# Two router tiles of each trunk turned in 32x32 blocks by VectorE instead of whole by TensorE, with another order of logits and output projections

## The chip, the cores and the metric

One Trainium2 chip, one of its cores. The metric is the device time of one execution in microseconds; the comparison is with the kernel before on the same chip. Engines are called TensorE (PE, with PEld for its weight loads), VectorE (DVE), ScalarE (ACT), GpSimd (POOL) and SyncE (SP).

## The reference

Two sequences of 512 tokens of width 1024 go through one layer of an encoder trunk and a final RMSNorm:

```python
def trunk(x, ...):
    u = rmsnorm(h, norm_mix_g)
    h = h + neighbourhood_attention(u, na_w_qkv, na_rpb, na_w_o)   # 16 heads of 64, window of 8 x 16 in a grid of 8 x 64
    u = rmsnorm(h, norm_ffn_g)
    h = h + expert_choice_ffn(u, router_w, moe_w_gate, moe_w_up, moe_w_down)
    return rmsnorm(h, final_norm_g)

def expert_choice_ffn(h, router_w, w_gate, w_up, w_down):
    aff = softmax(einsum('nd,de->ne', h, router_w))        # 512 tokens, 16 experts
    gate, idx = top_k(aff.T, 64)                           # each expert takes its 64 best tokens
    xs = h[idx]
    out = (silu(xs @ w_gate) * (xs @ w_up)) @ w_down * gate   # 1024 -> 2048 -> 1024
    ...                                                    # added to the tokens' rows
```

All inputs and outputs are float32.

## The kernel before

Each engine has its own program, an in-order list written out by hand, and they meet at semaphores. The two sequences are two trunks, b = 0 and 1. The attention of a trunk has four groups of four heads (`first_group` to `last_group`). Each float32 product of the trunks is made of three, of a high and a rest part of each operand: ScalarE casts the high part (`high`, `next_high`), VectorE subtracts (`rest_pair`, `split_x`). After the trunks come the 16 experts, first e = 0 for the first trunk's rows with whole float32 weights (`early_gate_up`, `early_third`), then a loop.

The change is at the end of `last_group`. There TensorE makes the output projection of the last two heads in eight jobs o0 to o7, each one half (512 columns) of one of four tiles of 128 tokens. A job goes to a bank of PSUM, and VectorE adds it to `xh`, the rows of h (`add_out`). The banks are shared by all jobs of the attention, as the lists of jobs say:

```python
O_JOBS = [(f"o{n}", b) for n, b in enumerate((5, 0, 1, 5, 0, 1, 5, 0))]
QK_JOBS = [("q0", 5), ("k0", 0), ("q1", 1), ("k1", 5)]
```

`full[bank]` counts the jobs that TensorE finished in a bank, `free[bank]` the jobs that were read out of it. A job is opened by `open_job`, which waits until `free[bank]` has reached the number of all jobs before it in that bank; `wait_copied` waits for one job's read.

The router of the experts needs each tile of `xh` turned (columns of the model on the partitions). `turn_h(b, i)` does that with 8 transposes of 128x128 on TensorE into two banks (2 and 3, or 6 and 7), ScalarE copies the first bank to `rt[i % 2]`, VectorE the second (`copy_h`). `quarter_logits(b, i)` multiplies with the router's weights in 16 small products, into four quadrants of bank 4; ScalarE copies that (`copy_part`), and `logits(b, i)` adds the quadrants with a last product. `h_squares` (ScalarE, `square` at line 916) sums the squares of a tile for the RMSNorm; `root`, `exp_logits` and `scale_h` follow once all tiles are done, the softmax of the logits is VectorE's. In trunk 0 ScalarE and VectorE also split the next trunk's x there (`split_x`, two halves of four chunks), and TensorE starts the next trunk's first queries, the job q0. In trunk 1 TensorE turns the rows that are known for expert 0 (`turn_early_rows`) and goes on to `early_gate_up`, while VectorE picks the second trunk's tokens; GpSimd gathers them and `first_rows` turns them.

The probabilities of attention are turned in another way in the first three groups: VectorE transposes 32x32 blocks within their partitions (`turn_blocks_pt`, line 1525), and 16 copies of 32x256 carry blocks between quadrants of partitions (`block_of`), some of them by ScalarE (`move_pt`, line 950), the others by GpSimd (line 746), which waits for each of its copies before the next. `SCALAR_MOVES` says how many are ScalarE's.

GpSimd's queue has nothing between the early rows' work and the stores of `xh` to memory (`store_rows`, line 734).

## Time and profile before

| | us |
|---|---|
| median of 3 runs | 1509.99 |
| lowest, highest | 1509.66, 1510.95 |
| the profiled execution | 1510.41 |
| its span, first to last instruction | 1508.3 |
| TensorE's mean granted clock | 0.999 |

The span is what the views of the trace cover, the time of an execution has some 2 us around it. Times in the rows are microseconds from the span's start, unless marked ns. In a row of a timeline "x8" stands for eight instructions of one kind behind one another, and the length is from the first's start to the last's end. A matmul is pipelined: it is shown with some 0.39 us, but the next one starts 0.23 after it. What stands in brackets is the engine's idle time before the instruction, and what ended it.

### The profile page before, as it was taken

What the parts mean: (1) busy time and instruction counts of PE and PEld (TensorE: products, weight loads), DVE (VectorE), ACT (ScalarE), POOL (GpSimd) and SP (SyncE); (2) the same over time, 40 slices, a digit from 0 to 9 for tenths busy, and PEclk for the clock granted to TensorE, in tenths of its full rate; (3) what the DMA queues carried; (4) which work ended last, traced back from release to release, by engine and by line L of the source; (5) the groups of instructions that cost most, each with busy time, mean ns of one, the idle gap of its engine ahead of it and who ended that gap; (6) DMA issues with size and microseconds to landing.
All of it is one profiled execution on the core that took longest, in us unless ns stands there. A gap on an engine that the chain in (4) does not pass through costs nothing.

```text
span 1508.3 us, 21957 instructions
## 1 busy us (share of the span) xinstructions
PE 1495.5 (99%) x7514; PEld 1211.8 (80%) x7514; DVE 1334.2 (88%) x1415; ACT 1287.2 (85%) x1613; POOL 431.4 (29%) x352
## 2 busy tenths in 40 slices
PE   9999999999999999999999999999999999999997
PEld 8888888888854887888888888888888888888876
DVE  7776887787865999999999999999999999999988
ACT  6787766676553799999999999999999999999997
POOL 0433203232223223232342423224232332520103
PEclk9999999999999999999999999999999999999999
DMA  9625457325576999999999999999999999999998
GB/s 348 214 71 182 147 168 265 98 83 172 205 263 216 413 420 394 413 402 395 411 400 406 391 403 404 405 402 400 408 393 399 406 401 404 395 414 380 391 394 346
DMA packets 156023, 498.57 MB, mean 331 GB/s; under 512 B 11008, under 2 KB 36736, under 8 KB 155968
## 3 DMA queue, kind: packets, MB, share of 16 engines
q1 hardware_dynamic: 144624, 461.54, 78.1%
q0 software_dynamic: 10048, 34.22, 7.5%
q10 hardware_dynamic: 1296, 2.10, 0.4%
q8 instruction: 32, 0.52, 0.1%
q14 instruction: 23, 0.19, 0.0%
HBM read 473.70 MB, written 20.97 MB: 328 GB/s over the span
## 4 chain that ended last, share of the span: by engine, by line
PE 87%; ACT 6%; DVE 2%; issue 2%; SPq 1%; DMA 1%; POOLq 0%; ACTq 0%; DVEq 0%
PE ps L2124 75%; PE ps L2173 3%; ACT w_high L1286 3%; PE ps L2442 2%; PE ps L2180 2%; PE ps L2290 1%; PE ps L2224 1%; ACT arena L950 1%; ACT arena L1257 1%; DVE w_rest L1437 1%; DMA raw<-w_qkv 1%; PE ps L2724 0%; PE ps L2438 0%; PE ps L2460 0%; SPq L525 0%
## 5 line engine op out<-in xcount | busy, mean ns | idle before, releaser
L1437 DVE TENSOR_TENSOR w_rest<-raw,w_high 128x2048 fp32r<-128x2048 f32 x212 | 479.2, 2290 | 36.7 <-ACT w_high L1286 25.4
L1286 ACT CAST w_high<-raw 128x2048 fp32r<-128x2048 f32 x184 | 352.7, 1918 | 16.6 <-PE ps L2124 13.8
L2124 PE MATMUL ps<-w_high,xt_high 128*128 128x512 f32 x984 | 305.1, 390 | 0.8 <-DVE w_rest L1437 0.8
L2124 PE MATMUL ps<-w_rest,xt_high 128*128 128x512 f32 x984 | 304.3, 389 | 0.0
L2124 PE MATMUL ps<-w_high,xt_rest 128*128 128x512 f32 x984 | 304.3, 389 | 0.0
L2124 PEld LDWEIGHTS ps<-w_high,xt_high 128*128 128x128 f32 x984 | 184.2, 188 | 41.6 <-DVE w_rest L1437 2.4
L1437 DVE TENSOR_TENSOR w_rest<-early,w_high 128x2048 fp32r<-128x2048 f32 x90 | 204.4, 2286 | 13.1 <-ACT w_high L1286 13.1
L2124 PEld LDWEIGHTS ps<-w_high,xt_rest 128*128 128x128 f32 x984 | 184.8, 188 | 38.5
L2124 PEld LDWEIGHTS ps<-w_rest,xt_high 128*128 128x128 f32 x984 | 184.7, 188 | 38.3
L1437 DVE TENSOR_TENSOR w_rest<-raw_more,w_high 128x2048 fp32r<-128x2048 f32 x92 | 206.0, 2274 | 4.7 <-ACT w_high L1286 4.6
L1257 ACT COPY arena<-arena 32x256 f32<-32x256 f32 x464 | 188.0, 405 | 10.7
L870 POOL DMA_INDIRECT h_rows<-xh,rows x15 | 109.8, 7320 | 303.2 <-ACT xh L1268 303.2
L1286 ACT CAST w_high<-early 128x2048 fp32r<-128x2048 f32 x90 | 172.5, 1918 | 9.9 <-PE ps L2124 8.0
L1286 ACT CAST w_high<-raw_more 128x2048 fp32r<-128x2048 f32 x92 | 176.1, 1916 | 2.9 <-PE ps L2124 1.9
L827 POOL DMA_INDIRECT xh<-u_rows,aff x60 | 137.5, 2291 | 78.0 <-DVE v L1941 50.0
L746 POOL COPY arena<-arena 32x256 f32<-32x256 f32 x182 | 91.8, 504 | 189.5 <-DVE arena L1525 179.2
L2124 PE MATMUL ps<-ut_high,w_high 128*128 128x512 f32 x240 | 95.5, 398 | 0.1
L2124 PE MATMUL ps<-ut_rest,w_high 128*128 128x512 f32 x240 | 93.6, 390 | 0.0
L2124 PE MATMUL ps<-ut_high,w_rest 128*128 128x512 f32 x240 | 93.5, 390 | 0.0
L861 POOL TENSOR_TENSOR xh<-xh,grow 128x1024 f32<-128x1024 f32 x15 | 36.2, 2414 | 197.7 <-DVE w_rest L1437 192.2
L938 ACT ACTIVATE arena<-arena,nmx 128x256 f32<-128x256 f32 x128 | 63.6, 501 | 31.6 <-DVE nmx L1515 31.0
L950 ACT COPY arena<-arena 32x256 f32<-32x256 f32 x202 | 82.0, 406 | 9.4 <-DVE arena L1525 4.4
(323 smaller groups left out, 2467.8 us busy)
## 6 DMA issues: line engine op xcount, KB each, us to landing
raw<-w_down SPq DMA_DIRECT2D x64, 1024.0 KB, 8.5
raw<-w_gate SPq DMA_DIRECT2D x62, 1024.0 KB, 7.8
raw<-w_up SPq DMA_DIRECT2D x62, 1024.0 KB, 9.5
raw_more<-w_down SPq DMA_DIRECT2D x32, 1024.0 KB
early<-w_down SPq DMA_DIRECT2D x32, 1024.0 KB, 8.0
raw_more<-w_gate SPq DMA_DIRECT2D x31, 1024.0 KB
raw_more<-w_up SPq DMA_DIRECT2D x31, 1024.0 KB
early<-w_gate SPq DMA_DIRECT2D x31, 1024.0 KB, 9.3
```

Of the source, the lines that this page charges most:

```text
L746: nc.gpsimd.tensor_copy(*block_of(n, half)).then_inc(pt_carried, 1)
L827: pool.indirect_dma_start(xg[:, t * SPAN:(t + 1) * SPAN], None, u_pieces, at).then_inc(gathered, 16)
L861: nc.gpsimd.tensor_tensor(tokens, tokens, weights, ALU.mult).then_inc(rows_scaled, 1)
L870: pool.indirect_dma_start(h_dram, bass.IndirectOffsetOnAxis(ap=rows[:, e:e + 1], axis=0), ys, None, compute_op=ALU.add).then_inc(scattered ...
L938: nc.scalar.activation(scores[hh % 2][:, i, :], scores[hh % 2][:, i, :], ACT.Exp, bias=nmx[:, hh % 2, i:i + 1], accum_out=psum_row[:, hh % ...
L950: nc.scalar.copy(*block_of(n, half)).then_inc(pt_moved, 1)
L1257: nc.scalar.copy(to_chunks[columns, :, tokens], from_blocks[tokens, :, columns]).then_inc(turn_step[h], 1)
L1286: nc.scalar.copy(w_high[:, i % SLOTS, :], src).then_inc(high_done, 1)
L1437: nc.vector.tensor_tensor(w_rest[:, j, :], src, w_high[:, j, :].bitcast(F32), ALU.subtract).then_inc(rest_done, 1)
L2124: done = nc.tensor.matmul(out, lhs, rhs, start=start and part == 0, stop=stop and part == 2)
L2173: nc.tensor.matmul(out[i], tokens[:, at], w_high[:, j:j + SHARED, kc * GC:(kc + 1) * GC], start=kc == 0 and tokens is ut_high, stop=False)
L2180: last = nc.tensor.matmul(out[i], ut_high[:, at], w_rest[:, j:j + SHARED, kc * GC:(kc + 1) * GC], start=False, stop=kc == KC - 1)
```

## The change

Tiles 0 and 1 of each trunk are no longer turned by TensorE. VectorE transposes the 32x32 blocks of the tile into `arena` (`turn_blocks_h`), then 16 copies of 32x256 carry them to `rt[i]` (`tile_block_of`): the first 6 (tile 0) or 8 (tile 1) by ScalarE, the others by GpSimd. `rt_dve` now counts VectorE's transposes too, `rt_act` ScalarE's single moves, and `pt_carried` GpSimd's. Tiles 2 and 3 are turned as before, without the wait for the copies of tiles 0 and 1.

TensorE's order is another: o3 to o6 follow one another. Then come two of eight steps of q0 (trunk 0) or the early rows (trunk 1), quarter logits 0, the turn of tile 2, o7, logits 0, quarter 1, the turn of tile 3, logits 1, quarter 2, then two more steps of q0 (trunk 0) or the first two early products (trunk 1), logits 2, quarter 3, in trunk 0 the last four steps of q0, and logits 3. VectorE and ScalarE follow suit.

```diff
--- before.py
+++ after.py
@@ -133,7 +133,23 @@
 
 def pool_moves(n):
 
-    return sum(map(by_blocks, range(n))) * MOVES - scalar_moves(n)
+    return sum(map(by_blocks, range(n))) * MOVES - scalar_moves(n) + n // HEADS * pool_tile_moves(len(TILE_SCALAR_MOVES))
+
+
+def pool_tile_moves(i):
+
+    return i * MOVES - sum(TILE_SCALAR_MOVES[:i])
+
+
+def scalar_tiles(b, i):
+
+    whole, turned = sum(TILE_SCALAR_MOVES), TILES - len(TILE_SCALAR_MOVES)
+    return b * (whole + turned) + sum(TILE_SCALAR_MOVES[:i]) + max(i - len(TILE_SCALAR_MOVES), 0)
+
+
+def tiles_turned(b, i):
+
+    return b * (TILES - len(TILE_SCALAR_MOVES)) + i - len(TILE_SCALAR_MOVES)
 
 
 def jobs_before(b, g, bank):
@@ -185,6 +201,7 @@
 TABLE_BANKS = ((4, 4), (6, 4))
 ROW_BANKS = (4, 6)
 SCALAR_MOVES = {(0, 0): (8, 8), (0, 1): (8, 8), (1, 0): (8, 11), (1, 1): (8, 8), (2, 0): (8, 8), (2, 1): (8, 10)}
+TILE_SCALAR_MOVES = (6, 8)
 
 
 def encoder_kernel(nc, x, x_t, g_mix, g_ffn_col, g_ffn, g_fin, w_qkv, bias, w_o, router_w, w_gate, w_up, w_down, identity, y):
@@ -514,6 +531,13 @@
             queries, keys = slice(a * QUARTER, (a + 1) * QUARTER), slice(c * QUARTER, (c + 1) * QUARTER)
             return (arena[keys, (TILES - 1) * tile, a * WIN:(a + 1) * WIN], arena[queries, 1 + tile, c * WIN:(c + 1) * WIN])
 
+        def tile_block_of(n, i):
+
+            a, c = n % QUARTERS, n // QUARTERS
+            tokens, dims = slice(a * QUARTER, (a + 1) * QUARTER), slice(c * QUARTER, (c + 1) * QUARTER)
+            return (rt[i][dims, :].rearrange("p (k a y) -> p a k y", a=QUARTERS, y=QUARTER)[:, a],
+                    arena[tokens, 2 * i, c * WIN:(c + 1) * WIN].rearrange("p (k y) -> p k y", y=QUARTER))
+
 
         @block.sync
         def _(sp):
@@ -765,6 +789,15 @@
                         shift_v(b, g)
                         shift_v(b, g + 1)
 
+            def move_tile(b, i):
+
+                at = pool_moves(HEADS * (b + 1) - GROUP) + pool_tile_moves(i)
+                pool.wait_ge(rt_dve, TILES * b + i + 1)
+                for n in range(TILE_SCALAR_MOVES[i], MOVES):
+                    nc.gpsimd.tensor_copy(*tile_block_of(n, i)).then_inc(pt_carried, 1)
+                    at += 1
+                    pool.wait_ge(pt_carried, at)
+
             nc.gpsimd.memset(v[:, 0, 0:P], 0.0).then_inc(zeros_done, 1)
             nc.gpsimd.memset(ones_of[0], 1.0).then_inc(zeros_done, 1)
             nc.gpsimd.memset(eps[:, :], EPS).then_inc(eps_done, 1)
@@ -807,6 +840,8 @@
                         on, of = slice(a * QUARTER, (a + 1) * QUARTER), slice(a * SPAN, (a + 1) * SPAN)
                         pool.dma_start(piece_g[on, :], g_ffn[:, of].broadcast_to([QUARTER, SPAN])).then_inc(grow_in, 16)
 
+                for i in range(len(TILE_SCALAR_MOVES)):
+                    move_tile(b, i)
                 for k in full:
                     pool.wait_ge(free[k], jobs_before(b + 1, None, k))
                 for i in range(TILES):
@@ -1015,8 +1050,14 @@
                     act.wait_ge(ssq_h, TILES * b + i)
                 square(TRUNKS + b, xh, i, squares_junk, ssq_h)
 
+            def move_tile(b, i):
+
+                act.wait_ge(rt_dve, TILES * b + i + 1)
+                for n in range(TILE_SCALAR_MOVES[i]):
+                    nc.scalar.copy(*tile_block_of(n, i)).then_inc(rt_act, 1)
+
             def copy_h(b, i):
-                act.wait_ge(rt_mm, 2 * (TILES * b + i) + 1)
+                act.wait_ge(rt_mm, 2 * tiles_turned(b, i) + 1)
                 nc.scalar.copy(rt[i % 2][:, 0:BANK], bank(ROUTER_BANKS[i % 2])).then_inc(rt_act, 1)
 
             def copy_part(b, i):
@@ -1183,15 +1224,17 @@
                 if b + 1 < TRUNKS:
                     k_made(b, GROUPS - 1)
                     split_x(0)
-                copy_h(b, 0)
+                move_tile(b, 0)
                 h_squares(b, 0)
-                for i in range(1, TILES - 1):
-                    copy_part(b, i - 1)
-                    copy_h(b, i)
-                    h_squares(b, i)
-                    if i == 1 and b + 1 == TRUNKS:
-                        act.wait_ge(early_mm, 1)
-                        nc.scalar.copy(early_xt, bank(EARLY_BANK)).then_inc(early_xt_done, 1)
+                move_tile(b, 1)
+                h_squares(b, 1)
+                if b + 1 == TRUNKS:
+                    act.wait_ge(early_mm, 1)
+                    nc.scalar.copy(early_xt, bank(EARLY_BANK)).then_inc(early_xt_done, 1)
+                copy_part(b, 0)
+                copy_h(b, 2)
+                h_squares(b, 2)
+                copy_part(b, 1)
                 if b + 1 < TRUNKS:
                     copy_h(b, TILES - 1)
                     copy_part(b, TILES - 2)
@@ -1575,8 +1618,14 @@
                 dve.wait_ge(rstd_mm, b + 1)
                 nc.vector.tensor_copy(rstd_t, bank(RSTD_BANKS[b])).then_inc(rstd_t_done, 1)
 
+            def turn_blocks_h(b, i):
+
+                for n in range(2 * i, 2 * i + 2):
+                    wait_copied(dve, b, GROUPS - 1, f"o{n}")
+                nc.vector.transpose(arena[:, 2 * i, :], xh[:, i, :].rearrange("p (k c j) -> p c k j", k=KC, c=QUARTERS)).then_inc(rt_dve, 1)
+
             def copy_h(b, i):
-                dve.wait_ge(rt_mm, 2 * (TILES * b + i) + 2)
+                dve.wait_ge(rt_mm, 2 * tiles_turned(b, i) + 2)
                 nc.vector.tensor_copy(rt[i % 2][:, BANK:2 * BANK], bank(ROUTER_BANKS[i % 2] + 1)).then_inc(rt_dve, 1)
 
             def first_rest(slot, part, parts, ready, count, done):
@@ -1767,13 +1816,14 @@
                 if b + 1 < TRUNKS:
                     copy_rstd(b + 1)
                 add_out(b, g, "o", 0, 3)
+                turn_blocks_h(b, 0)
                 if b + 1 < TRUNKS:
                     split_x(b + 1, 0, 2)
-                copy_h(b, 0)
-                add_out(b, g, "o", 3, 5)
+                add_out(b, g, "o", 3, 4)
+                turn_blocks_h(b, 1)
+                add_out(b, g, "o", 4, 5)
                 if b + 1 < TRUNKS:
                     rest_pair(b, "v", GROUPS)
-                copy_h(b, 1)
                 add_out(b, g, "o", 5, 7)
                 if b + 1 < TRUNKS:
                     split_x(b + 1, 2, KC // 2)
@@ -2379,26 +2429,26 @@
                     spread_rstd(b + 1)
                 pe.wait_ge(ot_done, 2 * (GROUPS * b + g + 1))
                 project_out(b, g, "o", 0, 3, o, (1,))
-                turn_h(b, 0)
                 project_out(b, g, "o", 3, 5, o)
-                quarter_logits(b, 0)
                 if b + 1 < TRUNKS:
                     pe.wait_ge(rstd_t_done, b + 2)
-                turn_h(b, 1)
-                project_out(b, g, "o", 5, 6, o)
-                logits(b, 0)
-                project_out(b, g, "o", 6, 7, o)
+                project_out(b, g, "o", 5, 7, o)
                 if b + 1 == TRUNKS:
                     turn_early_rows(b)
+                else:
+                    project_t(b + 1, None, "q0", pair_number(b + 1, "q", 0), 0, 2)
+                quarter_logits(b, 0)
+                turn_h(b, 2)
+                project_out(b, g, "o", 7, 8, o)
+                logits(b, 0)
                 quarter_logits(b, 1)
-                turn_h(b, 2)
-                turn_h(b, 3, (0,))
-                project_out(b, g, "o", 7, 8, o)
+                turn_h(b, 3)
                 logits(b, 1)
                 quarter_logits(b, 2)
-                turn_h(b, 3, (1,))
                 if b + 1 < TRUNKS:
-                    project_t(b + 1, None, "q0", pair_number(b + 1, "q", 0), 0, KC // 2)
+                    project_t(b + 1, None, "q0", pair_number(b + 1, "q", 0), 2, KC // 2)
+                else:
+                    first_early_gate_up(b)
                 logits(b, 2)
                 quarter_logits(b, 3)
                 if b + 1 < TRUNKS:
@@ -2450,12 +2500,17 @@
                     last = whole_gate_up(early_xt, kc, n, slice(CAP, P), slice(0, CAP), kc == 0, kc == KC - 1)
                 return last
 
+            def first_early_gate_up(b):
+
+                pe.wait_ge(early_xt_done, 1)
+                wait_copied(pe, b, GROUPS - 1, "o6")
+                wait_copied(pe, b, GROUPS - 1, "o7")
+                early_gate_up(0, (0,))
+
             def turn_h(b, i, halves=(0, 1)):
 
                 for half in halves:
                     wait_copied(pe, b, GROUPS - 1, f"o{2 * i + half}")
-                    if i >= 2:
-                        pe.wait_ge((rt_act, rt_dve)[half], TILES * b + i - 1)
                     for kc in range(half * KC // 2, (half + 1) * KC // 2):
                         last = nc.tensor.transpose(bank(ROUTER_BANKS[i % 2], 2)[:, kc * P:(kc + 1) * P], xh[:, i, kc * P:(kc + 1) * P],
                                                    ident[:, :])
@@ -2464,7 +2519,9 @@
             def quarter_logits(b, i):
 
                 pe.wait_ge(rw_done, 3)
-                pe.wait_ge(rt_act, TILES * b + i + 1)
+                pe.wait_ge(rt_act, scalar_tiles(b, i + 1))
+                if i < len(TILE_SCALAR_MOVES):
+                    pe.wait_ge(pt_carried, pool_moves(HEADS * (b + 1) - GROUP) + pool_tile_moves(i + 1))
                 for step in range(KC // QUARTERS):
                     if step:
                         pe.wait_ge(rt_dve, TILES * b + i + 1)
@@ -2544,10 +2601,7 @@
                     before_groups(b + 1)
 
 
-            pe.wait_ge(early_xt_done, 1)
-            wait_copied(pe, TRUNKS - 1, GROUPS - 1, "o6")
-            wait_copied(pe, TRUNKS - 1, GROUPS - 1, "o7")
-            early_gate_up(0)
+            early_gate_up(0, (1,))
             early_gate_up(1, (0,))
             turn_lists(1)
             early_gate_up(1, (1,))
```

## Rows read from the trace of the kernel before

**Rows 1.** The page, its parts 1 and 5
```profile
PE 1495.5 (99%) x7514; PEld 1211.8 (80%) x7514; DVE 1334.2 (88%) x1415; ACT 1287.2 (85%) x1613; POOL 431.4 (29%) x352
...
L1257 ACT COPY arena<-arena 32x256 f32<-32x256 f32 x464 | 188.0, 405 | 10.7
```

**Rows 2.** The timeline of TensorE, end of trunk 0; start, length, what
```profile
208.24 1.04 PE L2460 MATMUL ps<-ident,xh 128*128 128x128 f32 x8
209.03 0.48 PE L2124 MATMUL ps<-w_high,ut_high 128*128 128x512 f32 x1
...
211.96 0.64 PE L2473 MATMUL ps<-v,rw 128*32 128x128 f32 x16
...
224.08 0.29 PE L2480 MATMUL ps<-adder,gv 128*128 128x16 f32 x2
224.29 0.65 PE L2473 MATMUL ps<-arena,rw 128*32 128x128 f32 x16
224.87 0.50 PE L2124 MATMUL ps<-ut_high,w_high 128*128 128x512 f32 x1
...
227.72 0.29 PE L2480 MATMUL ps<-adder,gv 128*128 128x16 f32 x2
...
238.94 1.29 PE L2224 MATMUL ps<-qk 64*128 64x184 f32 x18
```

**Rows 3.** The timeline of VectorE, end of trunk 0
```profile
207.06 2.08 DVE L1557 TENSOR_TENSOR xh<-ps,xh 128x512 f32<-128x512 f32 x3
209.05 1.41 DVE L1592 SCALAR_TENSOR_TENSOR ut_rest<-early,g_col,ut_high 128x512 fp32r<-128x512 f32 x2
...
212.68 2.28 DVE L1437 TENSOR_TENSOR w_rest<-raw,w_high 128x2048 fp32r<-128x2048 f32 x1
...
236.43 1.29 DVE L1605 TENSOR_TENSOR qk<-early,qk 128x512 fp32r<-128x512 f32 x2 [2.12 <-ACT qk L957]
```

**Rows 4.** The timeline of ScalarE, end of trunk 0
```profile
220.99 2.57 ACT L998 ACTIVATE ut_high<-early,g_col 128x512 fp32r<-128x512 f32 x4
```

**Rows 5.** The views of lines 1525 and 746, ns min/median/max
```profile
L1525 DVE STREAM_TRANSPOSE arena<-arena x24: 1203/1245/1247, 41.1 to 380.8; 128x1024 f32<-128x1024 f32 x24
...
L746 POOL COPY arena<-arena x182: 391/398/2515, 42.5 to 384.8; 32x256 f32<-32x256 f32 x182
```

**Rows 6.** Timelines: GpSimd and VectorE in trunk 0, ScalarE in trunk 1
```profile
134.31 10.11 POOL L746 COPY arena<-arena 32x256 f32<-32x256 f32 x16 [17.71 <-DVE arena L1525]
...
137.39 1.69 DVE L1605 TENSOR_TENSOR qk<-early,qk 128x512 fp32r<-128x512 f32 x2
...
349.39 6.85 ACT L950 COPY arena<-arena 32x256 f32<-32x256 f32 x16
```

**Rows 7.** Timelines of TensorE, VectorE and ScalarE, end of trunk 1
```profile
436.89 0.40 PE L2480 MATMUL ps<-adder,gv 128*128 128x16 f32 x2 [0.47 <-ACT gv L1024]
...
420.15 2.06 DVE L1557 TENSOR_TENSOR xh<-ps,xh 128x512 f32<-128x512 f32 x3 [1.62 <-PE ps L2124]
...
421.94 0.59 ACT L1020 COPY v<-ps 128x512 f32<-128x512 f32 x1 [4.15 <-PE ps L2460]
422.43 1.06 ACT L916 ACTIVATE arena<-xh 128x1024 f32<-128x1024 f32 x1
...
433.20 1.28 ACT L1202 ACT_TABLE_LOAD   x1
...
434.98 0.27 ACT L1024 COPY gv<-ps 128x128 f32<-128x128 f32 x1
435.14 1.07 ACT L916 ACTIVATE arena<-xh 128x1024 f32<-128x1024 f32 x1
```

**Rows 8.** The timeline of TensorE where the first rows are turned
```profile
458.77 0.68 PE L2581 MATMUL ps<-ident,xh 64*128 64x64 f32 x8 [0.19 <-DMA xh<-u_rows,first_rows_at]
```

**Rows 9.** Stretches: us, busy of five engines, granted clock, DMA share, GB/s
```profile
1499.00:1500.00 1.00, 0.91 (x5) 0.46 (x3) 0.97 (x3) 1.00 (x2) 0.00 (x0) 1.00 1.02 418
...
1504.00:1505.00 1.00, 0.00 (x0) 0.00 (x0) 0.00 (x0) 0.00 (x0) 0.59 (x1) 0.68 0.00 0
```


## The prediction, made before the changed kernel was run

> **What bounds the kernel now.** I read the page first. TensorE is busy for 1495.5 of 1508.3 us [rows 1]. The reader should take from this that TensorE's stream has next to no holes, so that a microsecond put into it or taken out of it in the trunks arrives at the end, unless another engine becomes later than TensorE. Then I read the timelines of the engines around the end of each trunk, where the diff acts, because "99% busy" says nothing of which wait would end last there. In trunk 0 TensorE goes from the first turn of a router tile at 208.24 to the last logits at 227.72 without a hole worth naming, and starts the next trunk's scores at 238.94 [rows 2]. VectorE adds the output projections from 207.06 on [rows 3]. In trunk 1 the same stretch ends at 436.89 [rows 7]. What follows is two streams of equal length: TensorE's early expert products, and the routing (VectorE, then a gather), which let TensorE turn the first rows at 458.77 after a wait of 0.19 [rows 8].
>
> **What is removed.** Two turns of 8 transposes in each trunk. One takes 0.79 (208.24 to 209.03), with about 0.09 of switching 0.88 [rows 2]; four make 3.5 us of TensorE's stream. Four copies of ScalarE and four of VectorE go too.
>
> **What is added.** Each of the four tiles costs VectorE one 32x32-block transpose, 1.20 to 1.25 us in the 24 cases of the trace [rows 5], 1.17 from start to start. Then 16 copies of 32x256: ScalarE does 6 and 8 of them at 6.85/16 = 0.43 each, GpSimd 10 and 8 at 398 ns, 0.46 from start to start [rows 5, 6]. The new copies write runs of 32 elements instead of a contiguous row. For ScalarE such a copy stands on the page at 405 ns, the same as the other [rows 1]; for GpSimd I take the 398 too, between 391 and the 2515 of a copy that is held up [rows 5]. GpSimd is held up while VectorE works on two SBUF operands: its 16 copies from 134.31 took 10.11 us where 16 x 0.46 are 7.4, and VectorE's pair at 137.39 took 1.69 where it takes 1.29 alone [rows 3, 6]. So the two take turns: each such operation of VectorE gets about 0.2 longer, and lets one GpSimd copy through.
>
> The Trainium skill, page "SBUF — State Buffer", section "🔬 SBUF: two separate sides", calls this an exclusive lock for the length of an instruction. By that rule alone, with nothing let through between two operations of VectorE, GpSimd would stand still for all of that time; this is the third rival.
>
> **Trunk 0, step by step.** The new order puts o3 to o6 directly behind one another on TensorE. Two jobs take 2.93 with one switch (209.03 to 211.96) [rows 2], 1.37 each without. TensorE has them done at 208.24 + 4 x 1.37 = 213.7. Then it starts q0 of the next trunk, and q0 lies in bank 5, which o6 has just filled: `open_job` waits until VectorE has added o6. Before the change the router's work stood in between. VectorE's order up to there is: o2's addition free at 209.05; transpose 1.17; two parts of x split, 1.32 + 0.3 for GpSimd's turns (they take 1.41 in [rows 3]); o3 0.7; transpose 1.17 (behind o3's result); o4 0.6; the rest of v's weights 2.2 + 0.25 [rows 3]; o5 0.6; o6 0.7, so 218.0. TensorE stands from 214.0 (o6 itself waits 0.2 for o3's bank) to 218.1: **a new wait of about 4.1 us** on bank 5. Queued behind it on TensorE are everything of the router and all of the next trunk.
>
> From 218.1: two steps of q0 1.46; quarter logits 0 0.67 with the switch (0.58 from 224.29 to 224.87); turn of tile 2 0.85; o7 1.46; logits 0 0.21 (224.08 to 224.29); quarter 1 0.58; turn of tile 3 0.85; logits 1 0.21; quarter 2 0.58; two steps of q0 1.46; logits 2 0.21; quarter 3 0.58; four steps 2.85 (224.87 to 227.72) [rows 2]. Logits 3 stand at 230.1 instead of 227.72: TensorE is 2.3 us late. GpSimd doesn't add to this: tile 0's ten copies are done at about 217.8 (two during the split, five before the rest of v, one held during it, two behind) for a quarter that starts at 219.7, tile 1's eight at 222.4 for one at 222.8. This cover is thin, 0.4 us.
>
> What is late next: ScalarE's second split of x, which waits for the partial logits of tile 2. It started at 220.99 [rows 4]; now quarter 2 ends at 225.0 and it starts at 225.25, 4.26 later. From there ScalarE and VectorE are one chain without slack (squares, root, the cast of v's weights, the exponential, the four scalings, the casts of q and k) up to VectorE's rests at 236.43 + 1.29 [rows 3], which the scores at 238.94 need. They become 237.72 + 4.26 = 242.0, and TensorE alone would be there at 238.94 + 2.3 = 241.3. So trunk 0 costs **3.1 us**. Bounds: 2.3 if that chain has slack that I don't see, 4.0 if GpSimd is late by 0.9.
>
> **Trunk 1.** There is no q0, no split and no rest of weights, so that VectorE adds o6 in time: o2 is added from 421.5 on [rows 7], so that 422.12 + 1.17 + 0.7 + 1.17 + 3 x 0.6 is 427, TensorE has o6 ready at 426.9 and turns the early rows in between. Here ScalarE sets the pace. It had room between its copies (the square at 422.43 was followed by a wait) [rows 7]; now it runs in one piece from the end of the first transpose, 423.45: 6 moves 2.58, squares 1.15 (422.43 with its accumulator read), 8 moves 3.44, squares 1.15, the early rows' copy 0.5 (421.94 to 422.43), partial logits 0.2, copy of tile 2 0.5, squares 1.15, partial logits 0.2, table load 1.28, copy of tile 3 0.5, partial logits 0.16 (434.98 to 435.14) [rows 7]. The sum is 12.8: the squares of tile 3 start at 436.3 instead of 435.14. Root, last partial logits and last logits hang on them as before, so the routing is **1.15 us** late, and the gather of the first rows with it [rows 8]. TensorE arrives earlier at each step (o7 done near 431.0, the partial logits of tile 0 free at 432.5), so what it saves here, 1.8 us, turns into waits. The early product that is moved ahead of logits 2 (about 0.45) fills such a wait and buys nothing: the gather ends the stage. Bounds: with ScalarE's moves at 0.33 (14 of them, 1.4 less in all) the squares start 0.3 us ahead of before; at GpSimd 1 us later, nothing changes, as its last copy is due at 431.7.
>
> **Sum.** 3.1 + 1.15 = 4.25 on the span of 1508.3, so 1512.5; the profiled execution took 1510.41, 2.1 around its span, so 1514.7. It lies 0.4 above the median of the runs shown, 1509.99, which makes **1514.2**. The likeliest case's own range is 1513.0 to 1516.0.
>
> **Rivals.**
> 1. *The new wait is smaller than the sum says* (VectorE gets to o6 earlier, or the chain into the scores has slack, or ScalarE's moves pack tighter in trunk 1). For it: trunk 1 hangs on a sum of twelve small pieces. With 2.3 and 0, or 3.1 and -0.3: 1512.3 to 1512.8, 1512.0 with both, and down to 1511.2 if VectorE also gains most of a microsecond on the way to o6. Chance 0.19.
> 2. *Faster.* VectorE adds o6 before TensorE wants bank 5, so that the 3.5 us of transposes are taken out of a stream that is 99% busy: 1506.5. It is decided at one place: VectorE must be past o6 at 214.0, and it has 9 us of work from 209.05, where it may have 5. Only if the additions overtook the rest of v's weights would it fit, and the queue is in order. Chance 0.09.
> 3. *GpSimd is late in trunk 0.* If no copy passes while VectorE has its two-operand operations, tile 0 is ready at 220.0 and tile 1 at 223.6; the second split of x moves by 0.9 more: 1515.1, and with strided writes slower than 398 ns up to 1517. Chance 0.12.
> 4. *The clock falls in the wait.* TensorE's last product ended at 1499.9 (0.91 busy in the stretch from 1499), and the granted clock averages 0.68 over the stretch from 1504: it fell about 1504.4, some 4.4 us later [rows 9]; the wait I expect is 4.1. At the lower of the two levels, 1.2 GHz, a product takes twice the time. The work up to the last logits is 12 us at 2.4 GHz, so the price lies between 0 and 12 us, and no row shows how soon the clock comes back: 1515 to 1526. Chance 0.05. The Trainium skill, page "TensorE: Matmul & The Clock Gate", Part 1, says as well that an idle TensorE is put back to 1.2 GHz and that activity releases it; the row above agrees with the first half.
>
> **How the numbers follow.** My forecast has 0.55. 0.2%, 3.0 us, is about what a measurement of this kernel can tell from no change. The forecast lies 1.2 us beyond it, so that part of its own spread (0.05) falls within, with nearly all of rival 1 (0.15); faster is rival 2 and nothing else. Slower is 0.50 + 0.04 + 0.12 + 0.05 = 0.71, the same 0.20, faster 0.09. The range of 8 in 10 takes in the forecast, most of rival 1 and rival 3: 1511.2 to 1517.0.
>
> **What would show it.** In trunk 0: TensorE idle some 4 us in front of the first product of q0, released by VectorE's addition (line 1557 of before), and a smaller hole in front of the scores, released by the rests of q and k. In trunk 1: ScalarE without a gap from the first move to the last squares, small holes of TensorE in front of the logits, released by ScalarE's copies of the partial logits. GpSimd's copies in trunk 0 with two or three long ones, over 0.7 us. The granted clock 1.00 throughout. I am wrong if there is no hole in front of q0, or if the scores of trunk 1 come less than 2 us later than 238.94.

## The result: slower by 4 us, and the profile after

The changed kernel takes 1514.37 us (median of 11 runs, 1513.58 to 1516.2), the kernel before 1510.25 (1509.66 to 1511.16): a ratio of 1.0026, 95% interval [1.0017, 1.0034]. The profiled execution took 1513.75 with a span of 1511.9.

The page of the changed kernel, part 1; it answers to [rows 1]:

```profile
PE 1493.4 (99%) x7482; PEld 1208.8 (80%) x7482; DVE 1336.3 (88%) x1415; ACT 1293.4 (86%) x1637; POOL 449.3 (30%) x388
```

TensorE is busy 2.1 us less (32 transposes fewer, but some products slower), and yet the span is 3.6 longer: the time is in new waits. The view of the waits names them. TensorE of the changed kernel: what it waited for, us in total, times, longest:

```profile
PE ps L2174 <- DVE xh L1600: 3.7, 1, 3.7
PE ps L2537 <- ACT gv L1065: 2.3, 3, 1.1
```

**Trunk 0.** The timeline of TensorE from the last product of o6 on, where [rows 2] have the turns of tiles 0 and 1. This execution is 0.62 us ahead of the profiled one of before when it comes to the changed stretch (the first product behind the 1/rms products starts at 205.47 here and at 206.09 there), so 0.62 is added to its clock times wherever the two are compared; such a time is called aligned. The two products by which it is aligned, here and before:

```profile
205.47 0.47 PE L2174 MATMUL ps<-w_high,ut_high 128*128 128x512 f32 x1
```

```profile
206.09 0.47 PE L2124 MATMUL ps<-w_high,ut_high 128*128 128x512 f32 x1
```

The timeline itself:

```profile
213.01 0.40 PE L2174 MATMUL ps<-w_high,ut_high 128*128 128x512 f32 x1
217.07 0.80 PE L2174 MATMUL ps<-ut_high,w_high 128*128 128x512 f32 x1 [3.66 <-DVE xh L1600]
217.66 0.63 PE L2174 MATMUL ps<-ut_rest,w_high 128*128 128x512 f32 x1
...
219.93 0.68 PE L2530 MATMUL ps<-v,rw 128*32 128x128 f32 x16
...
231.30 0.40 PE L2537 MATMUL ps<-adder,gv 128*128 128x16 f32 x2 [0.57 <-ACT gv L1065]
...
242.66 1.61 PE L2274 MATMUL ps<-qk 64*128 64x184 f32 x24
```

TensorE stands 3.66 us in front of q0, released by VectorE's addition of o6. Then the six products of q0's first two steps take 2.86 (217.07 to 219.93), where six of before took 1.46. The logits of tile 3 wait 0.57 for ScalarE's copy of their partial logits, and the scores start at 243.28 aligned, 4.34 later than the 238.94 of [rows 2]. Why the six products are slow is in the view of stretches (us, busy of TensorE, its weight loads, VectorE, ScalarE and GpSimd, granted clock, DMA share, GB/s):

```profile
213.00:216.00 3.00, 0.41 (x2) 0.00 (x0) 3.00 (x4) 2.85 (x9) 2.88 (x3) 1.00 0.01 3
216.00:217.00 1.00, 0.00 (x0) 0.00 (x0) 1.00 (x3) 0.95 (x3) 0.88 (x3) 0.82 0.39 29
217.00:220.00 3.00, 2.93 (x10) 1.91 (x14) 1.48 (x3) 0.88 (x2) 2.69 (x6) 0.50 0.86 318
220.00:222.00 2.00, 2.00 (x28) 1.72 (x28) 0.33 (x1) 1.03 (x3) 1.31 (x4) 0.98 0.08 33
```

The granted clock fell to its lower level, 1.2 GHz, inside the wait, and was back at 2.4 GHz at about 220.

The timelines of VectorE, ScalarE and GpSimd, in this order, show what the wait is made of and who is in time. They answer to [rows 3], [rows 4] and [rows 6].

```profile
208.43 1.23 DVE L1625 STREAM_TRANSPOSE arena<-xh 128x1024 f32<-128x1024 f32 x1
209.59 1.51 DVE L1641 SCALAR_TENSOR_TENSOR ut_rest<-early,g_col,ut_high 128x512 fp32r<-128x512 f32 x2
...
211.80 1.25 DVE L1625 STREAM_TRANSPOSE arena<-xh 128x1024 f32<-128x1024 f32 x1
212.97 0.65 DVE L1600 TENSOR_TENSOR xh<-ps,xh 128x512 f32<-128x512 f32 x1
213.55 2.27 DVE L1480 TENSOR_TENSOR w_rest<-raw,w_high 128x2048 fp32r<-128x2048 f32 x1
215.74 1.28 DVE L1600 TENSOR_TENSOR xh<-ps,xh 128x512 f32<-128x512 f32 x2
...
241.10 1.29 DVE L1654 TENSOR_TENSOR qk<-early,qk 128x512 fp32r<-128x512 f32 x2 [2.59 <-ACT qk L992]
```

```profile
213.33 3.38 ACT L1057 COPY arena<-arena 32x256 f32<-32x256 f32 x8
...
225.68 2.56 ACT L1033 ACTIVATE ut_high<-early,g_col 128x512 fp32r<-128x512 f32 x4
...
231.01 0.25 ACT L1065 COPY gv<-ps 128x128 f32<-128x128 f32 x1
```

```profile
209.73 7.28 POOL L797 COPY v<-arena 32x256 f32<-32x256 f32 x10 [20.24 <-DVE arena L1625]
217.07 4.43 POOL L797 COPY arena<-arena 32x256 f32<-32x256 f32 x8
```

VectorE has only 0.1 us without work from the first transpose to the addition of o6 (208.43 to 217.02), so it and its order set the start of q0. GpSimd has tile 0 at 217.0 and tile 1 at 221.5, ahead of the quarters that need them. The rests of q and k end at 242.39, and TensorE comes to the scores at 242.66 with its own stream and no wait: its last product before them starts 0.31 earlier (242.35), as in the kernel before (238.63 and 238.94).

**Trunk 1.** The timelines of TensorE and ScalarE, which answer to [rows 7] and [rows 8]:

```profile
435.99 0.39 PE L2537 MATMUL ps<-adder,gv 128*128 128x16 f32 x2 [1.12 <-ACT gv L1065]
...
441.33 0.40 PE L2537 MATMUL ps<-adder,gv 128*128 128x16 f32 x2 [0.62 <-ACT gv L1065]
444.04 0.62 PE L2461 MATMUL ps<-ident,aff 128*64 128x128 f32 x4 [0.45 <-DVE aff L1956]
462.96 0.68 PE L2635 MATMUL ps<-ident,xh 64*128 64x64 f32 x8 [0.29 <-DMA xh<-u_rows,first_rows_at]
```

```profile
427.10 2.56 ACT L1057 COPY v<-arena 32x256 f32<-32x256 f32 x6 [5.59 <-DVE arena L1625]
...
435.20 0.57 ACT L1233 COPY v_off<-ps 128x512 f32<-128x512 f32 x1
...
439.58 1.07 ACT L951 ACTIVATE arena<-xh 128x1024 f32<-128x1024 f32 x1
```

A cast of ScalarE ahead of the changed stretch, here and before:

```profile
420.93 0.59 ACT L1003 CAST ut_high<-ps 128x512 fp32r<-128x512 f32 x1 [2.58 <-PE ps L2340]
```

```profile
417.21 0.59 ACT L968 CAST ut_high<-ps 128x512 fp32r<-128x512 f32 x1 [2.58 <-PE ps L2290]
```

So trunk 1 comes to this stretch 3.72 later than before. The squares of tile 3 are 4.44 later (439.58, before 435.14), so 0.72 of that is trunk 1's own; the first rows are turned 4.19 later (462.96, before 458.77), so of the routing's delay only 0.47 arrives.

**Outside the changed stretches.** The first rows are 4.19 late, the span is 3.6 longer, and this execution took 3.34 longer than the profiled one of before. From the first rows on the trace is 0.6 shorter than before (1048.9, before 1049.5), 0.5 of it behind the last 1/rms of the kernel (from 1506.12 to the end of 1511.9; before from 1502.06 to 1508.3). Around the span an execution of the changed kernel has 1.8 us and one of the kernel before 2.1. All kernels below share the second difference in every execution, and the one behind the last 1/rms in every profile. Why is open; the kernel before has only one profile.

### The profile page after: what moved, and what is told of

Same layout as the page of the kernel before. It is cut to its first block, busy times and chain, and to the rows that moved or that the text cites. A ratio compares the mean times of both kernels' runs of the same rounds, so it can differ in the third digit from the quotient of the medians.

```text
span 1511.9 us, 21954 instructions
## 1 busy us (share of the span) xinstructions
PE 1493.4 (99%) x7482; PEld 1208.8 (80%) x7482; DVE 1336.3 (88%) x1415; ACT 1293.4 (86%) x1637; POOL 449.3 (30%) x388
## 4 chain that ended last, share of the span: by engine, by line
PE 87%; ACT 6%; DVE 3%; issue 2%; DMA 1%; SPq 0%; POOLq 0%; ACTq 0%; DVEq 0%
PE ps L2174 75%; PE ps L2223 4%; ACT w_high L1329 2%; PE ps L2230 2%; PE ps L2492 2%; PE ps L2274 1%; PE ps L2340 1%; ACT arena L985 1%; DVE w_rest L1480 1%; ACT arena L1300 1%; DMA raw<-w_qkv 0%; PE ps L2778 0%; PE ps L2488 0%; ACT arena L951 0%; DVE xh L1600 0%
```

## Experiments

Eleven runs of eight kernels. "First rows" is the start of the turn of the first rows of the experts, counted from the first memset of the trace: 458.52 before, 462.71 after. From there to the end of the trace all kernels take 1048.9 to 1049.5 us (1049.5 is the kernel before alone), but for the one execution of experiment 6 in which the clock falls there.

**1. The wait filled.** To keep TensorE's clock up without touching the wait:

```
                 else:
+                    for _ in range(14):
+                        nc.tensor.matmul(bank(IDLE_BANK)[:, (TILES - 1) * P:TILES * P], ident[:, :], ident[:, :], start=True, stop=True)
                     project_t(b + 1, None, "q0", pair_number(b + 1, "q", 0), 0, 2)
```

> The changed kernel with 14 products of the identity by itself put on TensorE ahead of q0 in trunk 0 (into a bank that is overwritten later; they take about 0.23 us each, 3.2 in all, inside a wait of 3.66). Theory A, that the clock fell in the wait and made the six products of q0 behind it take 2.86 us instead of 1.46: the granted clock stays 1.00, the first product of q0 starts as late as in the changed kernel, the six take 1.4 to 1.5 us, and everything behind comes 1.3 us earlier: about 2.8 us above the kernel before, 1512.9. Theory B, that the clock is without influence and the six products were slow for another reason (their operands, VectorE's or GpSimd's accesses): the time stays 4 us above before, 1514.2. Theory C, that ScalarE's chain from the second split of x is what the scores wait for: less than half of the 1.3 us arrives, 1513.6 to 1514.2.

Measured: 1512.68 us, ratio 1.0014 [1.0005, 1.0023]; first rows 461.46, 1.25 earlier than after. The timeline of TensorE and two stretches of this kernel (each of the 14 products is counted as two):

```profile
213.45 3.29 PE L2440 MATMUL ps<-ident 128*128 128x128 f32 x28
217.27 0.50 PE L2174 MATMUL ps<-ut_high,w_high 128*128 128x512 f32 x1 [0.54 <-DVE xh L1600]
...
218.86 0.64 PE L2532 MATMUL ps<-v,rw 128*32 128x128 f32 x16
...
241.52 1.61 PE L2274 MATMUL ps<-qk 64*128 64x184 f32 x24
```

```profile
216.00:217.00 1.00, 0.73 (x7) 0.54 (x5) 1.00 (x3) 0.93 (x4) 0.88 (x3) 1.00 0.00 0
217.00:220.00 3.00, 2.73 (x27) 1.99 (x28) 1.68 (x3) 1.35 (x3) 2.69 (x6) 1.00 0.87 313
```

q0 can't start earlier, as VectorE sets that, but the clock stays at 1.00 and the six products take 1.59 instead of 2.86. Idle products, whose results nobody reads, gave back some 1.3 us in the trace and 1.7 in the medians (2.0 if each median is taken against that of the kernel before beside it, 1510.60 here). Theory A is borne out, with the time a little under its 1512.9. This shows that part of the loss was the clock. It also isolates the rest of trunk 0: aligned by 0.42 (205.67 here, 206.09 before) the scores stand at 241.94, 3.0 later than before, and ScalarE's second split (224.58 here) at 225.00.

**2. VectorE's rest of v behind the additions of o5 and o6.** This takes 2.27 us of VectorE's work out of the wait.

```
                 add_out(b, g, "o", 4, 5)
+                add_out(b, g, "o", 5, 7)
                 if b + 1 < TRUNKS:
                     rest_pair(b, "v", GROUPS)
-                add_out(b, g, "o", 5, 7)
```

> The changed kernel with VectorE's rest of v's weights (2.2 us) put behind the additions of o5 and o6 in trunk 0. Theory A, the wait on bank 5 and the clock that falls in it are what trunk 0 pays: the wait in front of q0 shrinks from 3.66 to about 1.5 us, the clock stays 1.00 (another 1.3 us), GpSimd's ten copies of tile 0 end about 2 us earlier as well; sum 3.5 us less than the changed kernel, 0.6 above before, about 1510.7. Theory B, that the work added for VectorE, ScalarE and GpSimd is the price and its order only moves the wait (the rest of v's weights, GpSimd's copies of tile 1 that it now holds up, then end the stage): not over 1.5 us less, 1512.7 or more.

Measured: 1512.62, ratio 1.0015 [1.0006, 1.0024]; first rows 462.62, in the profiled execution only 0.1 earlier than after. The timeline of TensorE and a stretch:

```profile
215.24 0.50 PE L2174 MATMUL ps<-ut_high,w_high 128*128 128x512 f32 x1 [1.46 <-DVE xh L1600]
...
221.82 0.65 PE L2530 MATMUL ps<-arena,rw 128*32 128x128 f32 x16 [1.79 <-POOL arena L797]
```

```profile
222.50:225.50 3.00, 3.00 (x27) 2.55 (x27) 0.69 (x1) 0.85 (x2) 1.59 (x4) 0.51 0.76 206
```

The wait for bank 5 shrank to 1.46, as it should. Then the moved instruction held up GpSimd's copies of tile 1 instead of tile 0, and TensorE waited 1.79 for them; and with two holes the clock fell all the same, this time behind the second. This is what Theory B named, the copies of tile 1 that the moved instruction holds up, and the time is within 0.1 us of its 1512.7. Theory A, which forecast 1510.7 and a clock of 1.00, is refuted: the wait that was taken away had a second one behind it.

**3. The same with both holes filled:** 5 idle products ahead of q0, 8 ahead of quarter 1.

```
+                    for _ in range(5):
+                        nc.tensor.matmul(bank(IDLE_BANK)[:, (TILES - 1) * P:TILES * P], ident[:, :], ident[:, :], start=True, stop=True)
                     project_t(b + 1, None, "q0", pair_number(b + 1, "q", 0), 0, 2)
...
+                if b + 1 < TRUNKS:
+                    for _ in range(8):
+                        nc.tensor.matmul(bank(1)[:, 0:P], ident[:, :], ident[:, :], start=True, stop=True)
                 quarter_logits(b, 1)
```

> The kernel rest_behind_o6 with TensorE's two waits of trunk 0 filled with products of the identity by itself: 5 in front of q0 (the wait was 1.46 us), 8 in front of quarter logits 1 (1.79 us). Theory A, that the clock fell because of these two waits though each is under 2 us, and cost some 1.3 us behind the second one: the clock stays 1.00, the turn of tile 3 takes 0.85 us to the next instruction instead of 1.65, and the time is 1.1 to 1.4 us under rest_behind_o6, about 0.7 above before, 1511.3. Theory B, that the clock falls for another reason at this place: no difference to rest_behind_o6, 2.0 above before.

Measured: 1512.21, ratio 1.0010 [1.0001, 1.0019], clock 1.00 in the whole stretch; first rows 461.47, 1.15 earlier than in experiment 2. The medians are only 0.4 apart, where 1.1 to 1.4 were expected. The eleven times of experiment 2 fall in two groups, six of 1512.1 to 1512.6 and five of 1513.2 to 1514.4, and its profile is one of the upper group (1513.57); with the holes filled the highest is 1513.02. That fits a clock which falls in some executions of experiment 2 and not in others, but it isn't shown: only one of them was profiled, and two of the upper five (1513.2 and 1513.5) have a mean granted clock of 0.999, no lower than most of the lower group.

**4. Trunk 0 alone and trunk 1 alone.** A switch per trunk chooses the new routing or that of before (order on TensorE, ScalarE and VectorE, GpSimd's copies, the counts of the semaphores). It stands at (True, False) for trunk 0 alone and at (False, True) for trunk 1 alone:

```
+BY_BLOCKS = (True, False)
...
-                for i in range(len(TILE_SCALAR_MOVES)):
+                for i in range(len(TILE_SCALAR_MOVES) if BY_BLOCKS[b] else 0):
                     move_tile(b, i)
```

> The change made in trunk 0 alone; trunk 1 as in the kernel before. Theory A (trunk 0 pays all but some half microsecond): 3.7 to 4.3 us above before, 1513.7 to 1514.3. The prediction's own split, 3.1 and 1.15: 1513.1. A theory that trunk 1's router, whose wait ends in the gather, carries most of it: under 1512.

> The change made in trunk 1 alone; trunk 0 as in the kernel before. Theory A: the squares of tile 3 start about 0.7 us later than in the kernel before, but the lists are turned with no wait for TensorE (0.35 before), so 0.4 to 0.5 us above before, 1510.5. The prediction's own value: 1.15 above, 1511.2. A theory that trunk 1 carries most: over 1512.

Measured: trunk 0 alone 1514.45 (median of 8), ratio 1.0026 [1.0015, 1.0036], first rows 4.07 later than before; trunk 1 alone 1509.80, ratio 0.9994 [0.9985, 1.0003], first rows 0.41 later. So trunk 0 carries all of the loss that the times can show. For trunk 0 Theory A is right. For trunk 1 it has the delay of the first rows right and the time 0.7 too high: the median is 0.8 below that of the kernel before beside it (1510.60), within what the measurement can tell. Trunk 1's 0.41 stands in the trace; in the time it is covered by what the changed kernels take less outside these stretches, 0.5 us behind the last 1/rms and 0.3 around the span.

**5. Is it ScalarE that sets trunk 1's pace?** The squares of tiles 0 and 1 of trunk 1 are taken over 32 of 1024 columns, so the router's 1/rms of these tokens, and with it the output, isn't the reference's.

```
+                if b and i < 2:
+                    c = TRUNKS + b
+                    nc.scalar.activation(squares_junk[:, 0:QUARTER], xh[:, i, 0:QUARTER], ACT.Square,
+                                         accum_out=ssq[:, TILES * c + i:TILES * c + i + 1]).then_inc(ssq_h, 1)
+                    return
                 square(TRUNKS + b, xh, i, squares_junk, ssq_h)
```

> The changed kernel; in trunk 1 ScalarE's squares of tiles 0 and 1 are summed over 32 of 1024 columns only, so the sums of squares and what hangs on them are not the reference's. Each takes some 0.2 us instead of 1.15. Theory A, that ScalarE, running in one piece, sets the pace of trunk 1: the squares of tile 3 start 1.6 to 1.9 us earlier, TensorE's wait in front of logits 0 (1.12) goes, the first rows are turned 1.4 to 1.7 us earlier; 2.4 to 2.8 above before, 1512.8. Theory B, that GpSimd's copies of tile 1 (done at 435.3, the quarter of tile 1 at 436.3) or TensorE decide: not over 0.8 us of it arrives at the squares of tile 3.

Measured: 1513.14, ratio 1.0018 [1.0009, 1.0027]; first rows 461.72, 1.0 earlier than after (1.4 to 1.7 expected). ScalarE's stretch from its first move (427.43) to the squares of tile 3 (438.70) takes 11.27 instead of 12.48, 1.2 less, between what Theory A (1.6 to 1.9) and Theory B (at most 0.8) allow. The waits of TensorE in this kernel:

```profile
PE ps L2542 <- ACT gv L1070: 1.0, 2, 0.6
...
PE ps L2535 <- POOL arena L797: 0.5, 1, 0.5
```

In both kernels 0.6 of the waits for ScalarE is trunk 0's. Trunk 1's part falls from 1.7 to 0.4, so ScalarE did set the pace, but only 1.2 of the 1.7 us arrives at its squares; 0.5 of wait for GpSimd's copies of tile 1 is new, next in line.

**6. An order that hides the added work.** In trunk 0, o7 goes ahead of q0, and q0's eight steps are spread in pairs between the router's pieces; VectorE adds o3 and o4, turns tile 1, adds o5 to o7 and takes the rest of v last; ScalarE takes the second split of x ahead of the squares. Of the diff, TensorE's order:

```
+                    project_out(b, g, "o", 5, 8, o)
+                    q0(0, 2)
+                    quarter_logits(b, 0)
+                    turn_h(b, 2)
+                    q0(2, 4)
+                    logits(b, 0)
+                    quarter_logits(b, 1)
+                    turn_h(b, 3)
+                    logits(b, 1)
+                    quarter_logits(b, 2)
+                    q0(4, 6)
+                    logits(b, 2)
+                    quarter_logits(b, 3)
+                    q0(6, KC)
```

> The changed kernel with another order in trunk 0: TensorE makes o3 to o7 and then q0 in pieces between the quarters; VectorE adds o3 and o4, transposes tile 1, adds o5 to o7, and does the rest of v's weights last; ScalarE splits the second half of x ahead of its copies of tile 2, with the squares behind. Theory A (the waits on bank 5 and on GpSimd and the fallen clock are all that trunk 0 pays, and the transposes that TensorE is spared are 1.76 us): TensorE has no wait over 0.5 us before the last logits, the clock stays 1.00, trunk 0 comes to 0.4 us faster to 0.8 us slower than before, since ScalarE's chain into the scores gets at most 0.9 us of slack; 1510.0 to 1511.0. Theory B, that the added work of ScalarE (4.9 us net of its two copies) is too much for the stretch in any order: 1.5 us or more above before, 1512 or more.

Measured: 1510.62 (1509.87 to 1513.06), ratio 1.0000 [0.9991, 1.0009]. The timeline of TensorE in trunk 0, its waits and the scores, and two stretches of the profiled execution, which is the slowest of its eleven:

```profile
220.57 0.64 PE L2549 MATMUL ps<-arena,rw 128*32 128x128 f32 x16 [1.08 <-POOL arena L797]
227.80 0.40 PE L2556 MATMUL ps<-adder,gv 128*128 128x16 f32 x2 [0.95 <-ACT gv L1065]
239.14 1.61 PE L2285 MATMUL ps<-qk 64*128 64x184 f32 x24
```

```profile
212.00:222.00 10.00, 8.92 (x74) 6.91 (x74) 8.43 (x12) 8.42 (x19) 8.84 (x18) 1.00 0.02 5
...
462.00:465.00 3.00, 3.00 (x10) 0.82 (x8) 2.96 (x3) 1.10 (x2) 0.00 (x0) 0.50 0.87 333
```

The wait for bank 5 is gone, the clock holds through trunk 0, and the change's 4 us are back in the median. In the trace the scores are at 239.73 aligned (by 0.59), 0.8 later than before, at the end of Theory A's range; its "no wait over 0.5 us" was missed. But the 3.5 us of transposes taken off TensorE don't show as a gain: TensorE waits 1.08 for GpSimd's copies of tile 1 and 0.95 for ScalarE's copy of the last partial logits instead. No kernel of the study beats the one before by more than the measurement can tell; the new routing in trunk 1 alone comes nearest (0.8 and 0.6 below it in experiments 4 and 7). (The clock of this one execution fell once later, between 461 and 462, when TensorE was at work again behind a wait of 1.56 for the gather that ended at 460.68; ten others end at 1509.9 to 1511.1.)

**7. The early product back behind the last logits,** with the new routing in trunk 1 alone, beside the kernel of experiment 4 once more.

```
                     if b + 1 < TRUNKS:
                         project_t(b + 1, None, "q0", pair_number(b + 1, "q", 0), 2, KC // 2)
-                    else:
-                        first_early_gate_up(b)
...
-            if not BY_BLOCKS[TRUNKS - 1]:
-                first_early_gate_up(TRUNKS - 1)
+            first_early_gate_up(TRUNKS - 1)
```

> The new routing in trunk 1 alone (trunk 0 as before), but the first early product stays behind the last logits, as before the change. Theory A (the product that was moved ahead gives back about 0.35 us, because it ended the stretch between the last logits and the turn of the lists): TensorE turns the lists 0.3 to 0.45 us later than with the product moved, the first rows come at 459.2 to 459.4 us where the run with the product moved had 458.93, and the time is 0.3 to 0.5 us above it. Theory B (as the prediction said, it fills a wait and buys nothing, the gather ends the stage): first rows within 0.1 us of the run with the product moved, and the same time.

> The same kernel as trunk1_alone, once more, on the chip of the run beside it, for a comparison of the two. Theory A: 0.3 to 0.5 us below the run with the late product, 1509.6 to 1510.4 us. Theory B: equal to it within 0.2 us.

Measured: late product 1511.78 (1509.43 to 1513.21), ratio 1.0006 [0.9997, 1.0015]; moved product 1509.71 (1509.26 to 1510.85), ratio 0.9995 [0.9986, 1.0004]. The medians are 2.1 apart, more than either theory said, while in the profiles (of executions of 1510.02 and 1510.46 us) the first rows stand at 459.10 with the late product and 459.45 with the moved one. Counted from the last logits, the way to the first rows is 21.8 us with the late product and 21.6 with the moved one. The lists are turned 3.05 behind the last logits with the late product and 2.71 with the moved one, as Theory A said, but little of it reaches the first rows. So the profiles alone would have said that the product is worth 0.2 us at most. But the eleven times of the late product fall in two groups, 1509.4 to 1510.4 and 1511.8 to 1513.2, and the profile was of the lower. The same kernel was profiled again for the upper one.

> One more profiled execution of trunk1_late_product, whose eleven times fell in two groups, five of 1509.4 to 1510.4 us and six of 1511.8 to 1513.2, while its profile is one of the lower group. Theory A (the clock falls at a wait for the gather in the higher group, as it did once with o7_first near 462 to 465 us): in an execution above 1511.5 us the granted clock is near 0.5 for some 3 us in the stretch of the first rows, behind a wait for the first gathered rows of 1 us or more, and the loss lies between the first rows and the table products. Theory B (a wait on a store or a weight load, the clock at 1.00): the loss lies elsewhere, at full clock.

> The same once more, so that at least one of the two is likely to be of the higher group; the same two theories with the same numbers.

Measured: 1511.69 and 1513.81, both of the upper group, first rows at 460.73 and 462.82. Stretches of this one kernel, first in the execution of 1510.02 us, then the second stretch alone in that of 1511.69, then both in that of 1513.81:

```profile
434.00:438.00 4.00, 2.32 (x42) 1.70 (x42) 1.39 (x6) 3.88 (x8) 0.49 (x1) 1.00 0.98 284
438.00:444.00 6.00, 6.00 (x30) 2.05 (x31) 4.33 (x18) 4.80 (x7) 1.05 (x2) 1.00 1.03 416
```

```profile
438.00:444.00 6.00, 6.00 (x24) 1.94 (x22) 2.77 (x12) 3.11 (x5) 0.52 (x1) 0.72 1.03 420
```

```profile
434.00:438.00 4.00, 2.32 (x42) 1.73 (x40) 1.12 (x4) 3.86 (x10) 0.81 (x2) 0.95 1.02 310
438.00:444.00 6.00, 6.00 (x16) 1.85 (x17) 2.05 (x11) 2.43 (x3) 0.52 (x1) 0.50 1.02 409
```

The granted clock of the second stretch is 1.00, 0.72 and 0.50, and the time goes with it. And the kernel with the moved product, over the stretch in which the late one was busy for 2.32 of 4 us:

```profile
434.00:438.00 4.00, 3.43 (x47) 2.02 (x45) 0.93 (x3) 3.88 (x10) 1.05 (x3) 1.00 1.01 311
```

Theory A had the right cause at the wrong place: the clock falls not at the gather but behind the small holes in front of the logits (2.8 us in three waits for ScalarE's partial logits), and the early products after them run at 1.2 GHz for a part of the stretch or for all of it, so that the first rows come 1.6 and 3.7 us later. In the execution of 1510.02 it held behind the same holes. The product between the holes keeps the clock up: in two series of eleven with the moved product no run is above 1510.9, in eleven with the late one six are.

## Why the prediction came out, point by point

The time forecast, 1514.2, lies within 0.2 us of the measured median, and the mechanism that was to carry it, a wait for bank 5 in front of q0, is there and is what costs the time. But two terms of the sum were off in opposite directions: trunk 0 cost 4.34 in the trace, forecast 3.1; trunk 1 cost 0.47, forecast 1.15. Their sum, 4.8, less the 0.62 by which this execution was ahead from the start, is the 4.19 by which the first rows are late. That the medians are 4.12 apart is no second proof of this: every changed kernel takes some 0.9 us less outside the changed stretches, which wasn't forecast, and the profiled execution is 0.6 below its kernel's median. So the size is in part luck: the clock, which was forecast not to fall, cost about what trunk 1 and the rest of the kernel gave back.

- *The wait on bank 5.* Forecast TensorE idle from 214.0 to 218.1, 4.1 us, released by VectorE's addition; measured 3.66, and q0 at 217.69 aligned. Each piece of VectorE's sum (transpose, split, rest of v, additions) is in its timeline in the forecast order. Right, 0.4 too long: VectorE has its pieces packed tighter.
- *"The granted clock 1.00 throughout."* This step failed. It was rival 4, with a chance of 0.05 and a price between 0 and 12 us. [rows 9] show a clock that held for some 4.4 us behind TensorE's last product, and the prediction took that single instance for a bound that the wait of 4.1 would stay below. It fell inside a wait of 3.66. The price was at the low end, 1.3 us in the traces (experiment 1), since the clock came back after 3.4 us. The profiled execution is the third fastest of eleven, with a mean granted clock of 0.997; the slowest, 1516.2, has 0.996, so the price can be higher than the traces show.
- *Trunk 0 without the clock.* Experiment 1 isolates it: scores 3.0 later against a forecast of 3.1, the second split of x at 225.00 aligned against 225.25.
- *What is late next.* This step failed in its place, though not in its size. The chain of ScalarE and VectorE into the scores is as late as forecast plus the clock: rests done at 243.01 aligned, forecast 242.0. But the hole in front of the scores, released by the rests of q and k, isn't there, with the wait filled neither. ScalarE's chain reaches TensorE earlier, at logits 3, which need ScalarE's copy of their partial logits behind the split, a table load, the squares and the root: TensorE waits 0.57 there (0.62 with the wait filled). This copy in the kernel before:

```profile
226.32 0.25 ACT L1024 COPY gv<-ps 128x128 f32<-128x128 f32 x1
```

With the forecast's 4.26 it ends at 230.83, where the prediction let logits 3 start at 230.1. The slack there was 1.15 (226.57 to 227.72), in front of the scores 1.22 (237.72 to 238.94): two nearly equal slacks made the forecast of 3.1 come out at the wrong wait. So "TensorE alone would be there at 241.3" was too early; it came at 243.28. The clock is 1.4 of these 2.0 and the wait 0.57; q0's start, 0.4 earlier than forecast, and small pieces cancel.
- *GpSimd.* Ten copies done at 217.6 aligned (forecast 217.8), eight at 222.1 (forecast 222.4), both in time. Rival 3 didn't happen. One copy of 2.37 us spans VectorE's rest of v (2.27), and the first two, under the split of x, took 0.83 and 0.75; the other seven took 0.40. The rule of the Trainium skill weighed there, page "SBUF — State Buffer", section "🔬 SBUF: two separate sides", a lock for the length of an instruction, is borne out by the first of these numbers; between the two instructions of the split, one copy was let through, at a price of 0.1 for VectorE (1.51, before 1.41).
- *Trunk 1, ScalarE sets the pace, 1.15.* ScalarE does run in one piece, and experiment 5 shows that it sets the pace. The squares of tile 3 were late by 0.72. From the first move to these squares ScalarE took 12.5 us (427.10 to 439.58), forecast 12.8: three squares with their reads took 1.06 each and not 1.15.
- *"The early product that is moved ahead buys nothing."* This step failed twice. At full clock the lists no longer wait for TensorE to be through with a product, and 0.2 us of the routing's delay are given back (21.6 instead of 21.8 from the last logits to the first rows). And it keeps the clock up: without it the median is 2.1 us higher in the kernel that has the new routing in trunk 1 alone (experiment 7). The prediction looked at what a filler does to the order of work, and not at what it does to TensorE's clock.
- *Rival 2, faster.* It needed VectorE past o6 at 214.0. It wasn't, and even with an order of work that takes this wait away (experiment 6) the gain doesn't come, as TensorE then waits for the copies.

## What to carry to other kernels

When transposes are taken off a TensorE that is 99% busy, what they separated moves together: look which bank the next job wants, and what stands between its last writer and the engine that empties it. Price a hole in TensorE's stream not only by its length but by the clock behind it, and give work that may be put anywhere to the places where there are holes: a filler whose own time buys 0.2 us was worth 2 in the median. When the times of a kernel fall in two groups, one profile shows one of them; profile again until both have been seen.

## What the runs showed of the hardware

The granted clock falls sooner than [rows 9] had suggested: inside an idle time of 3.66 us, behind two holes of 1.46 and 1.79 with products between, behind waits that sum to 2.8 us in front of small products, and once some 1.0 us after TensorE had gone back to work behind a wait of 1.56. It doesn't do so in every execution of the same kernel: experiment 7 shows both in its profiles. The Trainium skill, page "TensorE: Matmul & The Clock Gate", Part 1, says that the clock's two states are 1.2 and 2.4 GHz, and that how many slow products a kernel has differs from run to run. The traces agree, with products 0.43 us apart in the slow stretch and 0.23 outside it, and with mean granted clocks of 1.00, 0.72 and 0.50 over one stretch of one kernel.
